# Attention value products in two 64-row halves of the keys, one accumulator set, scores three groups ahead

## The chip, the cores and the metric

The kernel runs on the 8 cores of one Trainium2 chip. Each core computes one of the 8 sequences of the batch, and no core waits for another. The metric is device microseconds of the slowest core; less is better.

## The reference, cut to what matters

One encoder layer: a convolution branch and a differential-attention branch read the same normalised input, and one output projection joins them. The change lies in the attention: 4 heads, and for each head two softmaxes over the same values, of which the second is subtracted.

```python
def block(qblk):                      # 128 queries; here the kernel takes 256 at a time
    s1 = jnp.einsum("bhqd,bhkd->bhqk", qblk[0], k1).astype(jnp.float32) * scale
    s2 = jnp.einsum("bhqd,bhkd->bhqk", qblk[1], k2).astype(jnp.float32) * scale
    w = jax.nn.softmax(s1, axis=-1) - lam * jax.nn.softmax(s2, axis=-1)
    return jnp.einsum("bhqk,bhke->bhqe", w.astype(v.dtype), v)
...
o = rmsnorm(o, head_g) * jnp.asarray(1.0 - lam_init, dtype=o.dtype)
```

Sequence 2048, query and key width 64 for each of the two softmaxes, value width 128, in bfloat16 with float32 sums.

## The kernel before, in words

The program is written out by hand: each engine has its own list of instructions, and semaphores order them. Stages follow each other: input norm and projections, convolution, the pointwise projection (L284), the attention, and the output projection with the final norm (L343, L606, L611).

The attention works in **rounds**. A round `r` is one head and 256 queries; there are 4 x 8 = 32. A round has 8 **groups** `g`, each with 256 of the 2048 keys, so there are 256 groups. A group is:

- **scores** (L297, TensorE): 4 matmuls of 64 rows by 256 columns, for two key tiles and the two softmaxes `j`. The two `j` use the upper and the lower 64 rows of the array and write different banks of `PA`. `PA` holds two groups, so `scores(g)` waits until the exponentials of group `g-2` are done (L293).
- **exp** (L410, ScalarE): one instruction over 128 x 1024 scores, from `PA` to `Eb` in bfloat16. It waits for the scores (L407) and for a free `Eb` buffer (L409).
- **value products** (`pv`, L315, TensorE): 8 matmuls with all 128 rows (128 keys) and 129 columns; the last column is the sum of the weights. They add into `PB` over the whole round.

`PB` has two accumulator sets of two banks, `st = r % 2`. The first value product of a round waits until the drain of the round two before has read its set (L309); all of them wait for the exponentials (L310). TensorE's order is scores(0), scores(1), and then for each `g` scores(g+2), pv(g).

After the 8th group of a round VectorE drains the set (`drain`): reciprocals of the sums (L562), the factor of the second softmax (L564), one product for the first (L565) and two fused multiply-adds for the second (L570), all read from `PB`. After every odd round GpSimd squares (L697), VectorE sums (L577), GpSimd forms the reciprocal root (L703, L706), VectorE scales (L584), and GpSimd multiplies by the gate (L709). VectorE takes its instructions in order, so what it does for an odd round stands ahead of the next drain.

SP's queue loads the residual input (`xr`, 16 tiles) during the attention, transposes the gated result for the output projection and stores the output tiles. The output projection takes 16 tiles; tiles 0 to 11 need the first three quarters of the transposed result, tiles 12 to 15 the last.

Of the kernel before, what the change touches and what calls it, by code (L numbers as in the profile page):

```python
# [6 lines left out]
F32 = mybir.dt.float32  # L7
# [21 lines left out]
NG_ITERS = 32 * NP  # L29


def build():
# [75 lines left out]
    Eb, _ = sb("Eb", [128, 3, 2, 512], BF16, at=Z_at + 16384)  # L108
    at_t, _ = sb("at_t", [128, 2, 4, 128], F32, at=Z_at + 22528)
    at_o, _ = sb("at_o", [128, 2, 4, 128], F32, at=Z_at + 26624)  # L110
# [3 lines left out]
    junk5, _ = sb("junk5", [128, D], BF16, at=Z_at + 38912)  # L114
    xr_at = ([Z_at + 4096 * i for i in range(4)] + [Z_at + 30720, Z_at + 34816, W_at, W_at + 4096, Wc_at, Wc_at + 4096]
             + [u2_at + 4096 * i for i in range(3)] + [QT_at + 4096 * i for i in range(3)])
    xr = [sb("xr%d" % t, [128, D], F32, at=xr_at[t])[0] for t in range(NT)]
# [14 lines left out]
    d_xq = [sem("d_xq%d" % i) for i in range(3)]  # L132
# [32 lines left out]
    def prog_pe():  # L165
# [159 lines left out]
        scores(1)  # L325
        for g in range(NG_ITERS):
            if g + 2 < NG_ITERS:
                scores(g + 2)
            pv(g)

        def out_tile(t):
# [5 lines left out]
            if t in (2, 3):  # L337
                pe.wait_ge(s_dr, 145 + 5 * t)
# [14 lines left out]
    def prog_act():  # L353
# [52 lines left out]
        for g in range(NG_ITERS):  # L406
            act.wait_ge(s_sc, g + 1)  # L407
            if g >= 3:
                act.wait_ge(s_pv, g - 2)  # L409
            act.activation(out=Eb[:, g % 3, :, :], in_=PA[:, 2 * (g % 2):2 * (g % 2) + 2, :], func=AF.Exp,  # L410
                           scale=0.125).then_inc(s_e, 1)
# [37 lines left out]
    def prog_dve():  # L449
# [103 lines left out]
        def drain(r):  # L553
            st, sr, hh = r % 2, r // 2, r % 2
            rb = sr % 2
            Ov = PB[:, 2 * st:2 * st + 2, :].rearrange("p b (j c) -> p b j c", j=2)
# [8 lines left out]
            dve.tensor_tensor(out=at_o[:, rb, 2 * hh:2 * hh + 2, :], in0=Ov[:, :, 0, 0:128],  # L565
# [3 lines left out]
            for q2 in range(2):  # L569
                dve.scalar_tensor_tensor(out=at_o[:, rb, 2 * hh + q2, :], in0=Ov[:, q2, 1, 0:128],  # L570
# [29 lines left out]
        def residual(t):  # L600
            dve.wait_ge(s_po, t + 1)
            if t == 0:
                dve.wait_ge(d_xr, 16 * 13)
            if t >= 13:
                dve.wait_ge(d_xq[t - 13], 16)
# [15 lines left out]
        dve.wait_ge(d_xq[2], 16)  # L621
# [97 lines left out]
    def prog_sp():  # L719
# [41 lines left out]
        for t in range(6, 13):  # L761
            load_xr(t, d_xr)
# [9 lines left out]
        for t in range(13, NT):  # L772
            load_xr(t, d_xq[t - 13])
        transpose_yb(3)
        for t in range(NT - 1):
            sp.wait_ge(s_out, t + 1)
            sp.dma_start(out=ov[t // 4, t % 4], in_=xr[t][:]).then_inc(d_o, 16)
# [5 lines left out]
        sp.wait_ge(d_o, 16 * 17)  # L783
# [89 lines left out]
```

## Time and profile before

| | |
|---|---|
| runs | 579.48, 581.39, 582.44 us; median 581.39 |
| profiled execution, slowest core (core 6) | span 579.7 us; the other cores 574.6 to 579.0 |
| median above that span | 1.7 us |
| busy share over the whole span | TensorE 95%, ScalarE 60%, VectorE 45%, GpSimd 26% |
| attention on core 6 | first exp starts at 278.0 us, last at 515.6 us |

The span runs from the first to the last instruction of one profiled execution. A matmul's end in the profile is modelled and includes its way through the array, so matmuls overlap in the rows, and a busy TensorE says little about how fast it goes. A row of the timeline merges instructions of one kind: its start, the time from the first's start to the last's end, and their count.

### The profile page before, as it was taken

The numbers are of one execution on the slowest core, as the hardware profiler recorded it, in microseconds if no ns is written. First come the engines' busy times: TensorE is split into PE (matmuls) and PEld (weight loads), VectorE is DVE, ScalarE is ACT, GpSimd is POOL, SyncE is SP. The second block draws the span as 40 slices with busy tenths as digits, with TensorE's granted clock in tenths as the row PEclk, the third lists the DMA queues.
The fourth block names the chain that finished last, engine by engine and source line by source line (L and its number), as shares of the span: only waits on it lengthen the run. The fifth ranks groups of instructions, "written<-read, shape, count | busy, mean of one in ns | idle before, by whom it ended". The sixth has DMA issues, their size and how long they took to land.

```text
span 579.7 us, 12937 instructions; the slowest of 8 cores (574.6 to 579.7 us)
## 1 busy us (share of the span) xinstructions
PE 547.9 (95%) x4754; PEld 297.9 (51%) x4784; DVE 260.3 (45%) x475; ACT 346.6 (60%) x461; POOL 152.2 (26%) x164
## 2 busy tenths in 40 slices
PE   0799999999999999999989999999999999999995
PEld 0355444444444444444556666666666666664442
DVE  1477121353357896595323332222233333337766
ACT  2464211221100022692879999999999999964444
POOL 2232000046667876000012222222222222221000
PEclk9999999999999999999989999999999999999998
DMA  8976946150307358005891000000000001144334
GB/s 162 283 246 103 213 107 110 36 92 1 74 0 158 85 89 107 0 1 167 181 231 80 3 1 2 2 3 3 1 2 3 1 3 38 38 139 154 146 145 181
DMA packets 25052, 49.15 MB, mean 85 GB/s; under 512 B 11936, under 2 KB 16160, under 8 KB 23712
## 3 DMA queue, kind: packets, MB, share of 16 engines
q1 hardware_dynamic: 21440, 36.73, 21.0%
q0 software_dynamic: 3264, 11.54, 12.9%
q8 instruction: 40, 0.66, 0.5%
q14 instruction: 20, 0.16, 0.1%
q10 hardware_dynamic: 288, 0.07, 0.1%
HBM read 43.07 MB, written 8.39 MB: 89 GB/s over the span
## 4 chain that ended last, share of the span: by engine, by line
PE 55%; ACT 34%; issue 6%; DMA 3%; DVE 1%; ACTq 1%; POOL 0%; DVEq 0%; POOLq 0%
ACT Eb L410 33%; PE PA L196 24%; PE PA L203 10%; PE PA L343 5%; PE PB L241 5%; PE PB L343 4%; DMA wsl<-w_in 3%; PE PB L315 2%; PE PA L284 1%; PE PB L284 1%; PE PA L297 1%; PE PB L173 1%; ACTq L409 1%; PE PB L247 1%; PE PB L249 0%
## 5 line engine op out<-in xcount | busy, mean ns | idle before, releaser
L410 ACT ACTIVATE Eb<-PA 128x1024 bf16<-128x1024 f32 x256 | 235.6, 1119 | 15.3 <-PE PA L297 15.1
L315 PE MATMUL PB<-Vg,Eb 128*128 128x129 bf16 x2048 | 161.6, 222 | 2.2 <-issue 1.9
L315 PEld LDWEIGHTS PB<-Vg,Eb 128*128 128x128 bf16 x2048 | 117.0, 98 | 56.5 <-issue 56.4
L196 PE MATMUL PA<-hT,wsl 128*128 128x512 bf16 x628 | 137.7, 379 | 0.6
L297 PE MATMUL PA<-QT,KT 64*128 64x256 bf16 x1024 | 101.3, 272 | 1.5 <-ACT Eb L410 1.1
L196 PEld LDWEIGHTS PA<-hT,wsl 128*128 128x128 bf16 x640 | 62.6, 98 | 75.7 <-issue 0.4
L203 PE MATMUL PA<-wsl,hT 128*128 128x512 bf16 x241 | 57.3, 387 | 5.3 <-DMA wsl<-w_in 3.6
L562 DVE RECIPROCAL small<-PB 128x4 f32<-128x4 f32 x32 | 5.8, 183 | 117.6 <-PE PB L315 117.6
L697 POOL TENSOR_TENSOR at_t<-at_o 128x512 f32<-128x512 f32 x16 | 16.6, 1039 | 152.3 <-DVE at_o L570 152.3
L297 PEld LDWEIGHTS PA<-QT,KT 64*128 64x128 bf16 x1024 | 36.4, 93 | 30.3 <-issue 3.4
L387 ACT ACTIVATE csq<-cT 128x512 bf16<-128x512 f32 x16 | 10.1, 630 | 58.8 <-DVE cT L529 57.0
L203 PEld LDWEIGHTS PA<-wsl,hT 128*128 128x128 bf16 x248 | 23.7, 99 | 33.1 <-issue 8.1
L681 POOL TENSOR_TENSOR yt<-rA 128x512 bf16<-128x512 f32 x16 | 29.2, 1826 | 29.2 <-DVE rB L520 26.7
L377 ACT ACTIVATE thb<-PA 128x512 f32<-128x512 f32 x16 | 9.6, 597 | 44.0 <-PE PA L196 44.0
L241 PE MATMUL PB<-u,Wc 128*128 128x512 bf16 x141 | 33.3, 379 | 0.6 <-DVE cT L529 0.3
L415 ACT ACTIVATE junk<-xr 128x1024 bf16<-128x1024 f32 x15 | 15.8, 1056 | 29.5 <-DVE xr L606 29.5
L381 ACT ACTIVATE sga<-PA 128x512 bf16<-128x512 f32 x16 | 9.4, 597 | 40.0 <-PE PA L196 39.9
L681 POOL TENSOR_TENSOR yt<-rB 128x512 bf16<-128x512 f32 x16 | 30.8, 1923 | 0.0
L492 DVE SCALAR_TENSOR_TENSOR uT<-thb,PA 128x512 bf16<-128x512 f32 x16 | 11.0, 688 | 43.9 <-PE PA L196 41.1
L584 DVE SCALAR_TENSOR_TENSOR at_o<-at_o,small,hgB 128x128 f32<-128x128 f32 x64 | 18.2, 348 | 25.9 <-POOL small L706 25.9
L343 PE MATMUL PB<-wout,hT 128*128 128x512 bf16 x125 | 28.1, 379 | 0.2
L343 PE MATMUL PA<-wout,hT 128*128 128x512 bf16 x125 | 28.0, 379 | 0.2
(90 smaller groups left out, 487.4 us busy)
## 6 DMA issues: line engine op xcount, KB each, us to landing
xf<-x SPq DMA_DIRECT2D x16, 512.0 KB, 20.5
xr<-x SPq DMA_DIRECT2D x16, 512.0 KB, 9.6
out<-xr SPq DMA_DIRECT2D x15, 512.0 KB, 2.6
wsl<-w_in POOLq DMA_DIRECT2D x7, 1024.0 KB, 11.7
u<-uT SPq DMA_DIRECT2D x32, 64.0 KB, 4.0
QT<-yt SPq DMA_DIRECT2D x16, 128.0 KB, 5.9
KT<-yt SPq DMA_DIRECT2D x16, 128.0 KB, 2.3
wpw<-w_pw POOLq DMA_DIRECT2D x4, 512.0 KB, 7.0
```

The lines of the kernel that those rows point to most:

```text
L196: ins = pe.matmul(PA[:, g % 4, :], lhsT=wsl[:, slot, dt, col * 128:(col + 1) * 128], rhs=hT[:, dt, tc * 512:(tc + 1) * 512], start=(dt == ...
L203: ins = pe.matmul(PA[:, g % 4, :], lhsT=hT[:, dt, tt * 128:(tt + 1) * 128], rhs=wsl[:, slot, dt, :], start=(dt == 0), stop=(dt == 7))
L241: ins = pe.matmul(PB[:, g % 2, :], lhsT=Wc[:, g % 4, b, :], rhs=u2[:, g, b:b + TAU], start=(b == 0), stop=(b == NBL - 1))
L284: ins = pe.matmul(acc[:, j, :], lhsT=wpw[32 * j:32 * j + 32, g, et * 128:(et + 1) * 128], rhs=sT[32 * j:32 * j + 32, g, :], start=(g == 0) ...
L297: ins = pe.matmul(PA[:, 2 * (g % 2) + j, kp * 256:(kp + 1) * 256], lhsT=KT[64 * j:64 * j + 64, h, kt * 128:(kt + 1) * 128], rhs=QT[64 * j: ...
L315: ins = pe.matmul(PB[:, 2 * st + q2, j * 256:j * 256 + 129], lhsT=Eb[:, g % 3, j, kp * 256 + q2 * 128:kp * 256 + (q2 + 1) * 128], rhs=Vg[: ...
L343: ins = pe.matmul(acc[:, a + hf, :], lhsT=yT[:, ft, t * 128:(t + 1) * 128], rhs=wout[:, ft, hf * 512:(hf + 1) * 512], start=(ft == 0), sto ...
L410: act.activation(out=Eb[:, g % 3, :, :], in_=PA[:, 2 * (g % 2):2 * (g % 2) + 2, :], func=AF.Exp, scale=0.125).then_inc(s_e, 1)
L415: act.activation(out=junk5[:], in_=xr[t][:], func=AF.Square, accum_out=small[:, SS5 + t:SS5 + t + 1]).then_inc(s_f, 1)
L584: ins = dve.scalar_tensor_tensor(out=at_o[:, rb, i, :], in0=at_o[:, rb, i, :], scalar=small[:, RSA + 4 * rb + i:RSA + 4 * rb + i + 1], in1 ...
L681: pool.tensor_tensor(out=o, in0=i0, in1=i1, op=op).then_inc(s_add, 1)
L697: pool.tensor_tensor(out=at_t[:, rb, :, :], in0=at_o[:, rb, :, :], in1=at_o[:, rb, :, :], op=ALU.mult).then_inc(s_sq, 1)
```

## The change

Each value product is cut into two matmuls of 64 rows (the upper and the lower 64 keys of the tile), issued one after the other into different banks, so a group has 16 in place of 8. The upper and lower halves need all four banks of `PB`, so there is one accumulator set in place of two. After the last group of a round VectorE copies the lower half to a new buffer `ob`, adds the upper half to it, and drains from `ob`. The first value product of a round waits (new semaphore `dve_free`) until that addition of the round before is done. Scores are issued three groups ahead in place of two, and `Eb` has 5 buffers in place of 3; `PA` still holds two groups. To make room, 14 residual tiles are held in place of 16; two are loaded again from SP's queue after the first two stores.

```diff
+NE = 5
+NXR = 14
...
-    Eb, _ = sb("Eb", [128, 3, 2, 512], BF16, at=Z_at + 16384)
+    Eb, _ = sb("Eb", [128, NE, 2, 512], BF16, at=Z_at + 16384)
+    ob, _ = sb("ob", [128, 2, 2, 130], F32, at=Z_at + 34816)
...
         def pv(g):
             r, p = g // NP, g % NP
-            h, st = r // 8, r % 2
-            if p == 0 and r < 2:
-                pe.wait_ge(s_ya, 14 + 2 * r)
-            if p == 0 and r >= 2:
-                pe.wait_ge(s_dr, 5 * (r - 1))
+            h = r // 8
+            if g == 0:
+                pe.wait_ge(s_ya, 16)
+            if p == 0 and r > 0:
+                pe.wait_ge(s_dc, 2 * r)
             pe.wait_ge(s_e, g + 1)
             for kp in range(2):
                 kt = 2 * p + kp
                 for j in range(2):
                     for q2 in range(2):
-                        ins = pe.matmul(PB[:, 2 * st + q2, j * 256:j * 256 + 129],
-                                        lhsT=Eb[:, g % 3, j, kp * 256 + q2 * 128:kp * 256 + (q2 + 1) * 128],
-                                        rhs=Vg[:, kt, h, 0:129], start=(kt == 0 and j == 0), stop=(kt == NT - 1),
-                                        skip_group_check=True)
+                        for a in range(2):
+                            ins = pe.matmul(PB[:, 2 * a + q2, j * 256:j * 256 + 129],
+                                            lhsT=Eb[64 * a:64 * a + 64, g % NE, j,
+                                                    kp * 256 + q2 * 128:kp * 256 + (q2 + 1) * 128],
+                                            rhs=Vg[64 * a:64 * a + 64, kt, h, 0:129], start=(kt == 0 and j == 0),
+                                            stop=(kt == NT - 1), skip_group_check=True)
             ins.then_inc(s_pv, 1)
...
         scores(0)
         scores(1)
+        scores(2)
         for g in range(NG_ITERS):
-            if g + 2 < NG_ITERS:
-                scores(g + 2)
+            if g + 3 < NG_ITERS:
+                scores(g + 3)
             pv(g)
...
-            if g >= 3:
-                act.wait_ge(s_pv, g - 2)
+            if g >= NE:
+                act.wait_ge(s_pv, g - NE + 1)
...
             dve.wait_ge(s_pv, 8 * r + 8)
+            if r > 0:
+                dve.wait_ge(s_dr, 5 * r)
+            dve.tensor_copy(out=ob[:, :, :, 0:129], in_=lower).then_inc(s_dc, 1)
+            dve.wait_ge(s_dc, 2 * r + 1)
+            dve.tensor_tensor(out=ob[:, :, :, 0:129], in0=upper, in1=ob[:, :, :, 0:129],
+                              op=ALU.add).then_inc(s_dc, 1)
             if hh == 0 and sr >= 2:
                 dve.wait_ge(s_tail, sr - 1)
-            dve.reciprocal(out=zr, in_=Ov[:, :, :, 128]).then_inc(s_dr, 1)
+            dve.wait_ge(s_dc, 2 * r + 2)
+            dve.reciprocal(out=zr, in_=ob[:, :, :, 128]).then_inc(s_dr, 1)
...
+            if t in (3, 4):
+                sp.wait_ge(d_ot[t - 3], 16)
+                load_xr(NXR + t - 3, d_xq[t])
```

TensorE at the boundary from the second to the third round, before. `L297` are scores, `L315` value products; the semaphores in brackets are what the first matmul of a piece waits for (`act_exp` counts finished exponentials, `dve_drain` the steps of the drains). The row with `dve_drain` is the third round's first value product, and the four pieces after it are the next scores and value products.

```order
L297 MATMUL PA<-QT,KT 128x256 [waits act_exp]
L297 MATMUL PA<-QT,KT 128x256 x3
L315 MATMUL PB<-Vg,Eb 128x129 [waits dve_drain,act_exp]
L315 MATMUL PB<-Vg,Eb 128x129 x7
L297 MATMUL PA<-QT,KT 128x256 [waits act_exp]
```

TensorE at the boundary from the first to the second round, now (`L302` are scores, `L321` value products, `dve_free` counts the copies and additions of the merge).

```order
L302 MATMUL PA<-QT,KT 128x256 [waits act_exp]
L302 MATMUL PA<-QT,KT 128x256 x3
L321 MATMUL PB<-Vg,Eb 128x129 [waits dve_free,act_exp]
L321 MATMUL PB<-Vg,Eb 128x129 x15
L302 MATMUL PA<-QT,KT 128x256 [waits act_exp]
```

The piece of value products has 16 matmuls in place of 8, and its wait is for the addition of the round just ended, not for a drain of the round before that; the next scores stand behind it in the queue as before.

VectorE at one drain, before (`L562` to `L570`; `pe_pv` counts finished groups of value products).

```order
L562 RECIPROCAL small<-PB 128x4 [waits pe_pv]
L564 TENSOR_SCALAR small<-small 128x2 [waits dve_drain]
L565 TENSOR_TENSOR at_o<-PB,small 128x256
L570 SCALAR_TENSOR_TENSOR at_o<-PB,small,at_o 128x128 [waits dve_drain]
L570 SCALAR_TENSOR_TENSOR at_o<-PB,small,at_o 128x128
```

VectorE at one drain, now (`L571` and `L573` are the merge).

```order
L571 COPY ob<-PB 128x4x129 [waits pe_pv,dve_drain]
L573 TENSOR_TENSOR ob<-PB,ob 128x4x129 [waits dve_free]
L578 RECIPROCAL small<-ob 128x4 [waits dve_free]
L580 TENSOR_SCALAR small<-small 128x2 [waits dve_drain]
L581 TENSOR_TENSOR at_o<-ob,small 128x256
L586 SCALAR_TENSOR_TENSOR at_o<-ob,small,at_o 128x128 [waits dve_drain]
L586 SCALAR_TENSOR_TENSOR at_o<-ob,small,at_o 128x128
```

Two instructions over 516 elements stand ahead of the reciprocal, and only they read `PB`; the five others now read `ob`.

## Rows read from the trace of the kernel before

**Rows 1.** Cores: span and mean granted TensorE clock.
```profile
core 1: 578.1 us, clock 0.998
core 6: 579.7 us, clock 0.994
die 0 (median of its cores): 577.3 us, clock 0.998
die 1 (median of its cores): 576.6 us, clock 0.995
```

**Rows 2.** Stretches of core 6: length, busy time of each engine, granted clock, DMA share.
```profile
297.00:516.80 219.80, 219.22 (x2872) 142.65 (x2869) 67.77 (x225) 219.54 (x239) 50.96 (x60) 1.00 0.09 24
```

**Rows 3.** Timeline of ScalarE, 413 to 440 us: exponentials in a row.
```profile
411.87 28.64 ACT L410 ACTIVATE Eb<-PA 128x1024 bf16<-128x1024 f32 x31
```

**Rows 4.** Timeline of all engines, 294 to 299 us, after a pause of TensorE.
```profile
294.23 1.02 ACT L410 ACTIVATE Eb<-PA 128x1024 bf16<-128x1024 f32 x1 [2.19 <-PE PA L297]
...
294.99 0.61 PE L297 MATMUL PA<-QT,KT 64*128 64x256 bf16 x4
...
295.75 1.02 ACT L410 ACTIVATE Eb<-PA 128x1024 bf16<-128x1024 f32 x1 [0.50 <-PE PA L297]
...
296.50 0.39 PE L297 MATMUL PA<-QT,KT 64*128 64x256 bf16 x4
...
296.82 0.63 PE L315 MATMUL PB<-Vg,Eb 128*128 128x129 bf16 x8
297.05 2.85 ACT L410 ACTIVATE Eb<-PA 128x1024 bf16<-128x1024 f32 x3 [0.27 <-PE PA L297]
297.38 0.11 PEld L297 LDWEIGHTS PA<-QT,KT 64*128 64x128 bf16 x4
297.38 0.39 PE L297 MATMUL PA<-QT,KT 64*128 64x256 bf16 x4
...
298.26 0.39 PE L297 MATMUL PA<-QT,KT 64*128 64x256 bf16 x4
```

**Rows 5.** Timeline around 352 us: two exponentials, and the scores released by the second.
```profile
350.29 2.06 ACT L410 ACTIVATE Eb<-PA 128x1024 bf16<-128x1024 f32 x2
...
352.49 0.39 PE L297 MATMUL PA<-QT,KT 64*128 64x256 bf16 x4
```

**Rows 6.** Timeline around 408 us: end of a round, start of its drain.
```profile
407.06 0.63 PE L315 MATMUL PB<-Vg,Eb 128*128 128x129 bf16 x8
...
407.86 0.18 DVE L562 RECIPROCAL small<-PB 128x4 f32<-128x4 f32 x1 [1.28 <-PE PB L315]
...
408.15 0.23 DVE L564 TENSOR_SCALAR small<-small 128x2 f32<-128x2 f32 x1
```

**Rows 7.** VectorE by line and shape: busy us, mean ns of one.
```profile
L565 DVE TENSOR_TENSOR at_o<-PB,small 128x256 f32<-128x256 f32 x32 | 13.4, 418 | 0.0
...
L529 DVE TENSOR_SCALAR cT<-PB,colv 128x512 f32<-128x512 f32 x16 | 12.0, 748 | 8.3 <-PE PB L241 8.3
...
L516 DVE TENSOR_TENSOR rB<-PA,sinT 128x512 f32<-128x512 f32 x16 | 10.9, 680 | 0.0
```

**Rows 8.** TensorE's two waits ahead of a round's value products (duration, start).
```profile
L309 PEldq EVENT_SEMAPHORE  x1: 51/51/51, 400.2 to 400.2; - x1
...
L310 PEldq EVENT_SEMAPHORE  x1: 51/51/51, 400.3 to 400.3; - x1
```

**Rows 9.** Timeline of TensorE: 32-row matmuls of L284, full ones of L343.
```profile
273.77 3.82 PE L284 MATMUL PB<-sT,wpw 32*128 32x512 bf16 x64
...
517.56 6.85 PE L343 MATMUL PA<-wout,hT 128*128 128x512 bf16 x31
```

**Rows 10.** Pauses of TensorE and the clock after: core 1, then core 6.
```profile
292.09 0.51 PE L315 MATMUL PB<-Vg,Eb 128*128 128x129 bf16 x6 [1.38 <-issue]
...
292.00:296.00 4.00, 3.91 (x54) 2.61 (x54) 0.53 (x3) 2.92 (x4) 0.00 (x0) 1.00 0.99 173
...
292.83 0.70 PE L315 MATMUL PB<-Vg,Eb 128*128 128x129 bf16 x6 [1.87 <-issue]
...
294.00:296.00 2.00, 2.00 (x19) 1.39 (x18) 0.00 (x0) 1.27 (x2) 0.00 (x0) 0.50 1.05 174
```

**Rows 11.** Timeline of VectorE, 400 to 408 us: first and last step after an odd round.
```profile
400.30 0.18 DVE L562 RECIPROCAL small<-PB 128x4 f32<-128x4 f32 x1 [5.71 <-PE PB L315]
...
405.45 1.14 DVE L584 SCALAR_TENSOR_TENSOR at_o<-at_o,small,hgB 128x128 f32<-128x128 f32 x4 [1.62 <-POOL small L706]
```

**Rows 12.** First and last exp; TensorE's and VectorE's work after the attention.
```profile
L410 ACT ACTIVATE Eb<-PA x256: 1017/1138/1141, 278.0 to 515.6; 128x1024 bf16<-128x1024 f32 x128
...
L343 PE MATMUL PA<-wout,hT x125: 379/379/379, 517.6 to 565.5; 128*128 128x512 bf16 x125
...
523.81 2.35 DVE L606 TENSOR_TENSOR xr<-PA,xr 128x1024 f32<-128x1024 f32 x2
```

More of the change, by code:

```diff
@@ L113, in build @@
     fgB, _ = sb("fgB", [128, D], F32, at=u2_at + 12288)
-    junk5, _ = sb("junk5", [128, D], BF16, at=Z_at + 38912)
-    xr_at = ([Z_at + 4096 * i for i in range(4)] + [Z_at + 30720, Z_at + 34816, W_at, W_at + 4096, Wc_at, Wc_at + 4096]
+    junk5, _ = sb("junk5", [128, D], BF16, at=Z_at + 36928)
+    xr_at = ([Z_at + 4096 * i for i in range(4)] + [Wc_at, Wc_at + 4096, W_at, W_at + 4096]
              + [u2_at + 4096 * i for i in range(3)] + [QT_at + 4096 * i for i in range(3)])
-    xr = [sb("xr%d" % t, [128, D], F32, at=xr_at[t])[0] for t in range(NT)]
+    xr = [sb("xr%d" % t, [128, D], F32, at=xr_at[t % NXR])[0] for t in range(NT)]
     PA = nc.alloc_psum_tensor("PA", [128, 4, 512], F32)
@@ L131, in build @@
     d_xr, d_o = sem("d_xr"), sem("d_out")
-    d_xq = [sem("d_xq%d" % i) for i in range(3)]
+    d_xq = [sem("d_xq%d" % i) for i in range(5)]
+    d_ot = [sem("d_ot%d" % i) for i in range(2)]
+    s_dc = sem("dve_free")
     s_xtp, s_pj, s_cm, s_sm, s_pw, s_sc, s_pv, s_po = [
@@ L336, in out_tile @@
                 pe.wait_ge(s_e, NG_ITERS)
-            if t in (2, 3):
-                pe.wait_ge(s_dr, 145 + 5 * t)
+            if t == 2:
+                pe.wait_ge(s_dc, 64)
             if t >= 4:
@@ L407, in prog_act @@
             act.wait_ge(s_sc, g + 1)
-            if g >= 3:
-                act.wait_ge(s_pv, g - 2)
-            act.activation(out=Eb[:, g % 3, :, :], in_=PA[:, 2 * (g % 2):2 * (g % 2) + 2, :], func=AF.Exp,
+            if g >= NE:
+                act.wait_ge(s_pv, g - NE + 1)
+            act.activation(out=Eb[:, g % NE, :, :], in_=PA[:, 2 * (g % 2):2 * (g % 2) + 2, :], func=AF.Exp,
                            scale=0.125).then_inc(s_e, 1)
@@ L553, in drain @@
         def drain(r):
-            st, sr, hh = r % 2, r // 2, r % 2
+            sr, hh = r // 2, r % 2
             rb = sr % 2
-            Ov = PB[:, 2 * st:2 * st + 2, :].rearrange("p b (j c) -> p b j c", j=2)
+            lower, upper = [PB[:, 2 * a:2 * a + 2, :].rearrange("p b (j c) -> p b j c", j=2)[:, :, :, 0:129]
+                            for a in range(2)]
             zr = small[:, ZR + 8 * rb + 4 * hh:ZR + 8 * rb + 4 * hh + 4].rearrange("p (b j) -> p b j", j=2)
@@ L569, in drain @@
             for q2 in range(2):
-                dve.scalar_tensor_tensor(out=at_o[:, rb, 2 * hh + q2, :], in0=Ov[:, q2, 1, 0:128],
+                dve.scalar_tensor_tensor(out=at_o[:, rb, 2 * hh + q2, :], in0=ob[:, q2, 1, 0:128],
                                          scalar=nzc[:, q2:q2 + 1], in1=at_o[:, rb, 2 * hh + q2, :], op0=ALU.mult,
@@ L602, in residual @@
             if t == 0:
-                dve.wait_ge(d_xr, 16 * 13)
-            if t >= 13:
-                dve.wait_ge(d_xq[t - 13], 16)
+                dve.wait_ge(d_xr, 16 * 11)
+            if t >= 11:
+                dve.wait_ge(d_xq[t - 11], 16)
             dve.tensor_tensor(out=xr[t][:].rearrange("p (a c) -> p a c", a=2), in0=acc_of(t),
@@ L620, in prog_dve @@
         dve.wait_ge(s_po, NT)
-        dve.wait_ge(d_xq[2], 16)
+        dve.wait_ge(d_xq[4], 16)
         dve.tensor_tensor(out=xr[last][:, 0:512], in0=acc_of(last)[:, 0, :], in1=xr[last][:, 0:512],
@@ L760, in prog_sp @@
         sp.wait_ge(s_pw, 4)
-        for t in range(6, 13):
+        for t in range(6, 11):
             load_xr(t, d_xr)
@@ L771, in prog_sp @@
         sp.wait_ge(s_sc, NG_ITERS)
-        for t in range(13, NT):
-            load_xr(t, d_xq[t - 13])
+        for t in range(11, NXR):
+            load_xr(t, d_xq[t - 11])
         transpose_yb(3)
@@ L776, in prog_sp @@
             sp.wait_ge(s_out, t + 1)
-            sp.dma_start(out=ov[t // 4, t % 4], in_=xr[t][:]).then_inc(d_o, 16)
+            sp.dma_start(out=ov[t // 4, t % 4], in_=xr[t][:]).then_inc(d_ot[t] if t < 2 else d_o, 16)
+            if t in (3, 4):
+                sp.wait_ge(d_ot[t - 3], 16)
+                load_xr(NXR + t - 3, d_xq[t])
         ol = ov[3, 3]
@@ L782, in prog_sp @@
         sp.dma_start(out=ol[:, 512:1024], in_=xr[NT - 1][:, 512:1024]).then_inc(d_o, 16)
-        sp.wait_ge(d_o, 16 * 17)
+        sp.wait_ge(d_o, 16 * 15)
     prog_pe()
```

6 lines of the change are left out of this document (3 added, 3 removed).

## The prediction, made before the changed kernel was timed

> **What bounds the kernel now.** I read the spans of the cores first [rows 1]: the cores agree within 1%, so one of them, core 6, can stand for all. The stretches come next. From 297 to 516.8 us ScalarE is busy 219.54 of 219.80 us and TensorE 219.22 [rows 2]; the attention is this stage, 41% of the span, and which of the two full engines sets its pace has to be read from the timeline, since a matmul's end is modelled.
>
> ScalarE: 31 exponentials in a row take 28.64 us from the first start to the last end [rows 3]. The last one alone lasts 1.14 us, the longest form [rows 12], so they follow each other every (28.64 - 1.14) / 30 = 0.917 us. TensorE: after a pause it runs as fast as it can, and scores start at 296.50, 297.38 and 298.26 [rows 4], one group every 0.88 us. It needs 0.88, ScalarE 0.917: the stage runs at ScalarE's pace, and TensorE has 0.04 us to spare per group. 256 x 0.917 = 234.7 us is the stage's floor; from 278.0 to 515.6 plus the last exp it took 238.7 [rows 12], so at most 4 us could be won here by a faster TensorE.
>
> **The change, part by part.**
>
> *Value products.* In TensorE's 0.88 us the value products start 0.32 us after the scores, and the next scores 0.56 us after them [rows 4]. The 8 products themselves advance by (0.63 - 0.22) / 7 = 0.058 us each, where 0.22 is the tail of one, 0.45 us for 8; two pairs of 64-row scores of 256 columns take about 0.22 us. The rest, 0.10 us on either side, stands where the array goes from 64 rows to 128 and back. With 64-row products throughout it should go. Are two 64-row products as quick as one of 128 rows? No row shows 129 columns in pairs. Four 32-row matmuls side by side do: 64 of 512 columns take 3.82 us, 0.06 us each, where full ones take 6.85 / 31 = 0.22 [rows 9]. That bounds the pair from below: 0.057 us. Weight loads for 64 rows issue four in 0.11 us [rows 4], 16 in less than the 0.45. From above, the two would go one after the other, 0.113 us (a rival, below). I take 0.057: pairs of scores in this very loop overlap already. A group is then 0.22 + 0.45 = 0.67 us of TensorE, 0.21 less than now. Worth nothing by itself, as ScalarE's 0.917 covers it.
>
> The Trainium skill ("TensorEngine Tiling (Array Packing)", Key Properties) states that changing the tiling mode drains TensorE. The 0.10 us on either side agree. By that rule alone 512 changes of 0.10 us would go, 51 us, if TensorE set the pace.
>
> *The merge and the one set.* Now the round's end. Call the last group of a round 7 and the next ones 8 to 12, and let time 0 be the end of exp 8. TensorE's order is scores 10, products 7, scores 11, products 8, scores 12. Scores 10 wait for exp 8, because `PA` holds two groups. The steps:
>
> 1. Scores 10 start 0.14 after the exp they wait for: 350.29 + 2.06 = 352.35, and 352.49 [rows 5]. Products 7 follow 0.22 later and end 0.63 after that [rows 4]: 0.99.
> 2. VectorE starts 0.17 after the last product: 407.06 + 0.63 = 407.69, and 407.86 [rows 6]; that reciprocal has two waits, as the copy will. 1.16.
> 3. The copy of 516 elements. Nothing like it is in the rows as a copy. Above: 0.748 us for 512 elements from `PB` with one scalar; below: 0.418 for 256; nearest: 0.680 for 512 from `PA` [rows 7]. I take 0.69 for 516. 1.85.
> 4. The addition waits for it: a dependent VectorE instruction starts 0.11 after the end (407.86 + 0.18 = 408.04, and 408.15) [rows 6]. Then 0.69 again, bounds as above. 2.65.
> 5. TensorE's two waits stand 0.1 us apart even when both are met [rows 8], then the 0.14 of step 1: products 8 start at 2.90.
> 6. Products 8 take 0.45, scores 12 behind them 0.39 [rows 4]: 3.74.
> 7. Exp 12 starts 0.15 after its scores (294.99 + 0.61 = 295.60, and 295.75) and ends 1.02 later [rows 4]: 4.91.
>
> At its own pace ScalarE would end exp 12 at 4 x 0.917 = 3.67. It has exps 9, 10 and 11 to do meanwhile, and runs dry for 4.91 - 3.67 = 1.24 us. The third group of lead does not help: scores 11 still need exp 9, as two groups is what `PA` holds, and products 7 now stand behind scores 10, one exp later than before. After the stall TensorE (0.67) catches up within a group, so the loss neither grows nor is won back. It comes 31 times: 38.4 us.
>
> Bounds: both instructions at 0.418 make it 0.70 a round, 22 us; both at 0.748, and pairs at 0.066 (the products count twice in the chain), 1.5 a round, 46 us.
>
> On this the skill has a rule that speaks against the change: the same page, PSUM Bottleneck, says that tiling speeds up TensorE but not the evacuation of PSUM, which can become the bottleneck. The rows agree; by the rule, the sum is a loss in each round, as worked out above.
>
> *VectorE behind the merge.* An odd round's chain from the reciprocal to the end of the scaling takes 405.45 + 1.14 - 400.30 = 6.29 us [rows 11]. Now it starts at 2.76 and ends at 9.05; the next copy is due 8 x 0.917 + 1.24 + 1.16 = 9.73 later than time 0. It fits, by 0.7 us. If rounds stayed at 7.33 us it would not: the copy would be due at 8.49 and be late by 0.6.
>
> *Five `Eb` buffers.* ScalarE's wait for a buffer is for products five groups back, done long before: nothing.
>
> *Residual tiles.* Two loads (tiles 14 and 15) move behind the stores of tiles 3 and 4 in SP's queue, each after a wait for a store issued about 10 us earlier. The output stage issues 16 tiles over 517.6 us to beyond 565 [rows 12], so tile 14 is wanted some 25 us later than its load is issued. Nothing. The last drain ends 1.5 us later, so the first residual addition (523.81) comes at 525.3; TensorE is by then two tiles ahead of it and needs its bank only for tile 4, at 531: nothing.
>
> *More instructions.* TensorE gets 2048 more matmuls and as many loads. Covered by its 0.25 us of slack per group, except where it pauses by itself, waiting for nothing that the profile shows, as it did for 1.38 and 1.87 us [rows 10]; one more such pause would be 1 to 2 us, which lies within the range.
>
> **Sum.** The profiled execution's 579.7 us plus 38.4 is 618.1; its span lies 1.7 below the median of the runs, so the run is predicted at 581.4 + 38.4 = 619.9: 620 us. By the bounds of the merge, 603 to 628; with 0.2 us less in the waits, which I read from few rows, 597; with pairs at 0.08 us, 632.
>
> **Rivals.**
>
> *The lead covers the merge (faster).* If TensorE takes products 7 early enough, or VectorE's merge is short enough, ScalarE never runs dry and the stage falls to its floor of 234.8 us: 3.9 less on core 6, 577.5. It decides at a chain 1.24 us shorter, that is, both VectorE instructions together in 0.14 us in place of 1.38. For it: exps 9 to 11 give ScalarE 2.75 us of work while TensorE stands. Against it: every row of VectorE.
>
> *TensorE sets the pace after all (faster).* If ScalarE could go much faster than 0.917 and only follows TensorE, a round is 8 x 0.67 plus a pause: from the last product's last column (0.16 before its modelled end) to products 8, less scores 11: 0.16 + 0.17 + 0.69 + 0.11 + 0.69 + 0.25 - 0.22 = 1.85, 7.21 us against 7.33 now. 31 x 7.21 + 5.36 = 229: 5.8 less, 575.6. This is what the rule on the drain would make of the change. Against it: 0.917 holds through 31 exponentials while TensorE has shown 0.88.
>
> *The clock falls in the pause (slower still).* TensorE will stand from 1.45 (end of scores 11) to 2.90, 1.45 us in each round. A pause of 1.38 us on core 1 left the granted clock at 1.00 (2.4 GHz); after 1.87 us on core 6 it was 0.50 (1.2 GHz) for the stretch from 294 to 296 [rows 10]. Price of one fall, from the exps at 294.23, 295.75 and 297.05 [rows 4]: 2.82 - 2 x 0.917 = 0.99 us. In every round: 31 us more, 650; in half of them 635.
>
> *The pairs go in turn.* Then 16 products take 0.90, a group 1.12, TensorE sets the pace, and a round is 8 x 1.12 + 1.85 = 10.8 us: 31 x 10.8 + 9.0 = 344 against 234.7, 691 us. Against it the overlapping pairs of scores.
>
> **How the numbers follow.** Forecast as summed 0.66; clock 0.14; pairs in turn 0.06; lead covers 0.05; TensorE's pace 0.05; something else that leaves the time where it is 0.04. Range 597 to 652: the forecast's bounds and the clock's cases, leaving out 0.20. The forecast's own range is 597 to 632. Half a per cent (2.9 us) is about what a measurement of this kernel can tell from no change; slower by more 0.86, faster by more 0.10, within 0.04.
>
> **What the profile after will show.** Right: each 8th exponential with an idle of about 1.1 to 1.3 us ahead of it, ended by scores; TensorE idle some 1.4 us ahead of the first products of a round, ended by VectorE's addition; a copy and an addition of about 0.69 us each, 32 times; the seven other exponentials 0.917 apart; products following scores by 0.22 and not 0.32. The first step to look at is the chain from the last product to the first of the next round: 1.9 us. Wrong: exponentials without gaps at the round's end, or closer than 0.917; a copy far below 0.69; the granted clock at 0.50 in many rounds; products of one group over 0.6 us.

## The result: 631.6 us, slower by 8.6%

The changed kernel took 631.59 us in the median (629.11 to 633.00), the kernel before 581.37 beside it: 1.0862 times the time, with an interval of 1.0829 to 1.0894. Predicted were 620 and a range of 597 to 652. The direction and the place were right; the size was 12 us short. Some executions take longer because the cores of one die, or of both, show a lower granted clock; the medians here and below are of the others, and where a profiled execution was such a one, its undisturbed cores are read.

Spans of the cores first, as in [rows 1]. All cores lost alike, and the granted clock, 0.994 to 0.999 before, is lower on all of them:

```profile
core 1: 630.6 us, clock 0.970
core 6: 626.6 us, clock 0.976
die 0 (median of its cores): 627.8 us, clock 0.981
die 1 (median of its cores): 626.9 us, clock 0.977
```

The groups of the page (busy us and mean ns of one; idle time of the engine before them and what ended it), and the queue for instructions (packets, MB, share), which had 40 packets before:

```profile
q8 instruction: 56, 0.92, 0.6%
...
L418 ACT ACTIVATE Eb<-PA 128x1024 bf16<-128x1024 f32 x256 | 240.3, 1045 | 60.4 <-PE PA L302 60.2
L321 PE MATMUL PB<-Vg,Eb 64*128 64x129 bf16 x4096 | 172.7, 225 | 50.9 <-ACT Eb L418 40.7
...
L571 DVE COPY ob<-PB 128x516 f32<-128x516 f32 x32 | 22.3, 696 | 117.9 <-PE PB L321 117.9
```

ScalarE, which hardly ever waited [rows 2], now waits 60 us for scores, of which 11.4 stand ahead of the first exponential as before, and TensorE 51 us ahead of value products. Where they wait, the exponentials by themselves tell; all instructions of their line on core 1, first and last start, then what ended the idle time before them (us, times):

```profile
L418 ACT ACTIVATE Eb<-PA x256: 1017/1042/1092, 278.3 to 566.5; 128x1024 bf16<-128x1024 f32 x128
...
  PE PA L302: 60.2, 49
```

The first starts 0.5 us later than before on this core (277.8), and the span ends 64.1 us after the last one's start, as before (578.1 - 514.0). All but 0.5 us of the loss lies in the attention. One boundary between two rounds on core 1, in the timeline (start, us, engine, line; idle before and what ended it):

```profile
402.68 0.40 PE L302 MATMUL PA<-QT,KT 64*128 64x256 bf16 x4
...
402.89 0.63 PE L321 MATMUL PB<-Vg,Eb 64*128 64x129 bf16 x16
...
403.59 0.40 PE L302 MATMUL PA<-QT,KT 64*128 64x256 bf16 x4
403.70 0.69 DVE L571 COPY ob<-PB 128x516 f32<-128x516 f32 x1 [0.72 <-PE PB L321]
404.50 0.70 DVE L573 TENSOR_TENSOR ob<-PB,ob 128x516 f32<-128x516 f32 x1
...
405.45 0.63 PE L321 MATMUL PB<-Vg,Eb 64*128 64x129 bf16 x16 [1.46 <-ACT Eb L418]
...
405.90 0.40 PE L302 MATMUL PA<-QT,KT 64*128 64x256 bf16 x4
...
406.45 7.44 ACT L418 ACTIVATE Eb<-PA 128x1024 bf16<-128x1024 f32 x8 [1.17 <-PE PA L302]
```

The last products of a round end at 403.52. The copy and the addition follow, the first products of the next round start 0.25 us after the addition's end (405.20), the scores queued behind them 0.45 later, and ScalarE has run dry for 1.17 us. The row names an exponential as what ended TensorE's idle time, but the exp it needs was long done: the row of ScalarE before ends at 406.45 - 1.17 = 405.28, three exponentials (2.75 us) after it. VectorE's addition is the wait that came last. This is also where a row's label must be read with care: the 40.7 us on the page under "ACT Eb" are VectorE's.

ScalarE alone, later on the same core, shows how regular this is:

```profile
441.16 7.44 ACT L418 ACTIVATE Eb<-PA 128x1024 bf16<-128x1024 f32 x8 [1.17 <-PE PA L302]
450.31 1.02 ACT L418 ACTIVATE Eb<-PA 128x1024 bf16<-128x1024 f32 x1 [1.71 <-PE PA L302]
451.60 6.75 ACT L418 ACTIVATE Eb<-PA 128x1024 bf16<-128x1024 f32 x7 [0.27 <-PE PA L302]
...
459.53 7.44 ACT L418 ACTIVATE Eb<-PA 128x1024 bf16<-128x1024 f32 x8 [1.17 <-PE PA L302]
...
468.14 7.44 ACT L418 ACTIVATE Eb<-PA 128x1024 bf16<-128x1024 f32 x8 [1.17 <-PE PA L302]
```

From 459.53 to 468.14 is a round of 8.61 us: 8 x 0.917 = 7.33 and 1.28 lost. The round from 450.31 is longer: it began with 1.71 us idle and one more gap of 0.27. There the clock had fallen. Stretches of core 1 (length, busy us of PE, PEld, DVE, ACT and POOL, granted clock, DMA share):

```profile
440.00:446.00 6.00, 5.37 (x137) 4.67 (x139) 1.35 (x5) 4.84 (x6) 0.00 (x0) 1.00 0.01 3
446.00:452.00 6.00, 4.47 (x79) 3.97 (x81) 2.93 (x8) 4.02 (x5) 1.04 (x1) 0.74 0.02 4
```

From the ends of all exponentials I worked out what each round takes over 8 x 0.917 us. An undisturbed round loses 1.27 to 1.28; from the fifth round on, 3 to 5 rounds of each core lose 2.2 to 2.4 instead, each with such a fall, to 0.50 (1.2 GHz). The second and third rounds lose up to 7.6 us, which the prediction did not price so high. TensorE on core 1 there:

```profile
296.37 0.41 PE L321 MATMUL PB<-Vg,Eb 64*128 64x129 bf16 x8
301.03 0.62 PE L321 MATMUL PB<-Vg,Eb 64*128 64x129 bf16 x8 [4.25 <-issue]
...
302.23 1.02 ACT L418 ACTIVATE Eb<-PA 128x1024 bf16<-128x1024 f32 x1 [4.34 <-PE PA L302]
```

In the middle of one group's 16 products, which share all their waits, TensorE stands for 4.25 us on nothing that the profile shows, while the DMA engines are full (share 0.97 from 294 to 298 us, 0.85 from 298 to 302). Before, such pauses lasted 1.38 and 1.87 us [rows 10].

### The profile page after: what moved, and what is told of

Read it like the earlier page. It is cut to its first block, busy times and chain, and to the rows that moved or that the text cites. A ratio compares the mean times of both kernels' runs of the same rounds, so it can differ in the third digit from the quotient of the medians.

```text
span 630.6 us, 17223 instructions; the slowest of 8 cores (623.6 to 630.6 us)
## 1 busy us (share of the span) xinstructions
PE 535.9 (85%) x6832; PEld 331.2 (53%) x6832; DVE 304.9 (48%) x539; ACT 351.4 (56%) x461; POOL 152.2 (24%) x164
## 4 chain that ended last, share of the span: by engine, by line
PE 58%; ACT 27%; issue 10%; DMA 3%; DVE 1%; ACTq 1%; POOL 0%; DVEq 0%; POOLq 0%
ACT Eb L418 26%; PE PA L201 22%; PE PA L208 9%; PE PB L321 7%; PE PA L351 4%; PE PB L246 4%; PE PB L351 4%; PE PA L302 3%; DMA wsl<-w_in 3%; PE PA L289 1%; PE PB L289 1%; PE PB L178 1%; ACTq L417 1%; PE PB L252 0%; PE PB L254 0%
## 5 line engine op out<-in xcount | busy, mean ns | idle before, releaser
L418 ACT ACTIVATE Eb<-PA 128x1024 bf16<-128x1024 f32 x256 | 240.3, 1045 | 60.4 <-PE PA L302 60.2
L321 PE MATMUL PB<-Vg,Eb 64*128 64x129 bf16 x4096 | 172.7, 225 | 50.9 <-ACT Eb L418 40.7
L321 PEld LDWEIGHTS PB<-Vg,Eb 64*128 64x128 bf16 x4096 | 150.7, 99 | 61.7 <-issue 59.6
L302 PE MATMUL PA<-QT,KT 64*128 64x256 bf16 x1024 | 107.2, 283 | 16.7 <-ACT Eb L418 7.5
L571 DVE COPY ob<-PB 128x516 f32<-128x516 f32 x32 | 22.3, 696 | 117.9 <-PE PB L321 117.9
L302 PEld LDWEIGHTS PA<-QT,KT 64*128 64x128 bf16 x1024 | 41.6, 98 | 42.4 <-issue 42.1
```

What stands on the lines that cost most here:

```text
L302: ins = pe.matmul(PA[:, 2 * (g % 2) + j, kp * 256:(kp + 1) * 256], lhsT=KT[64 * j:64 * j + 64, h, kt * 128:(kt + 1) * 128], rhs=QT[64 * j: ...
L321: ins = pe.matmul(PB[:, 2 * a + q2, j * 256:j * 256 + 129], lhsT=Eb[64 * a:64 * a + 64, g % NE, j, kp * 256 + q2 * 128:kp * 256 + (q2 + 1) ...
L418: act.activation(out=Eb[:, g % NE, :, :], in_=PA[:, 2 * (g % 2):2 * (g % 2) + 2, :], func=AF.Exp, scale=0.125).then_inc(s_e, 1)
L571: dve.tensor_copy(out=ob[:, :, :, 0:129], in_=lower).then_inc(s_dc, 1)
```

## The experiments

The theory: with one accumulator set the first products of a round wait for VectorE's merge, and 31 such waits cost 38 to 40 us. Against it stood the rivals on the lead, on the clock and on the products themselves. The rest of 50 us had to be found.

**Two ahead.** The scores' lead as before, nothing else.

```diff
-        scores(2)
...
-            if g + 3 < NG_ITERS:
-                scores(g + 3)
+            if g + 2 < NG_ITERS:
+                scores(g + 2)
```

> The changed kernel with scores issued two groups ahead in place of three; all else as changed (split products, one set, merge, five buffers). Theory (the stall is the chain from a round's last products over the merge to the next round's first products, and the third group of lead only puts both ends one exp later): no difference, a stall of 1.28 us in each of 31 rounds as now, 626 to 637 us, ratio to before 1.077 to 1.095. Rival (the longer lead hides 0.92 us of each merge, and without it the stall is 2.2 us): about 660 us, ratio 1.135.

Measured 629.54 us, 1.0839 (1.0809 to 1.0869), rounds that lose 1.27 us. The two intervals overlap: the third group of lead is worth nothing that these runs can tell.

**Copy only.** The addition is taken out, with its two waits.

```diff
             dve.tensor_copy(out=ob[:, :, :, 0:129], in_=lower).then_inc(s_dc, 1)
-            dve.wait_ge(s_dc, 2 * r + 1)
-            dve.tensor_tensor(out=ob[:, :, :, 0:129], in0=upper, in1=ob[:, :, :, 0:129],
-                              op=ALU.add).then_inc(s_dc, 1)
```

> The changed kernel without the addition of the upper half: it leaves out the upper 64 keys of each tile from the result, so only its time counts. TensorE's work is unchanged; the merge is one VectorE instruction in place of two. Theory (the chain): 0.70 + 0.10 = 0.80 us off the stall of 1.28, so 0.48 us times 31, 15 us over the floor; with the early pauses 597 to 608 us, the changed kernel being at 631.6. Rival (the split products or TensorE's clock cost the time, and the merge is a small part): 620 us or more.

Measured 603.05 us, 1.0366 (1.0335 to 1.0396). Undisturbed rounds lose 0.475 us, 0.80 less than with the addition, which is its 0.70 and the 0.10 ahead of it. One boundary on core 3:

```profile
401.02 0.70 DVE L571 COPY ob<-PB 128x516 f32<-128x516 f32 x1 [5.44 <-PE PB L321]
...
401.97 0.63 PE L321 MATMUL PB<-Vg,Eb 64*128 64x129 bf16 x16 [0.66 <-DVE ob L571]
...
402.97 7.44 ACT L418 ACTIVATE Eb<-PA 128x1024 bf16<-128x1024 f32 x8 [0.37 <-PE PA L302]
```

0.80 us less of merge are 0.80 us less of stall. TensorE's pause is now 0.66 us and not 1.46, and no core shows a fall of the clock after the third round.

**One set with whole products.** The kernel before, with 128-row products, no merge, and one accumulator set: the first product of a round waits for the drain of the round just ended.

```diff
-            h, st = r // 8, r % 2
+            h, st = r // 8, 0
...
-            if p == 0 and r >= 2:
-                pe.wait_ge(s_dr, 5 * (r - 1))
+            if p == 0 and r >= 1:
+                pe.wait_ge(s_dr, 5 * r)
```

> The kernel before with one accumulator set: whole 128-row products, no merge, two groups ahead, each round's first product waits for the drain of the round just ended. Theory (one set is the price, whatever the tiles): products 7 end at 0.14 + 0.32 + 0.63 = 1.09, the drain takes 0.17 + 1.56, products 8 start 0.25 later at 3.07, then 0.56 + 0.39 + 0.15 + 1.02 = 5.19 against 3.67, a stall of 1.5 us: 46 us, 620 to 636 us, as slow as the changed kernel without a single split product. Rival (the 64-row tiles themselves are slower): under 590 us.

Measured 647.21 us, 1.1136 (1.1100 to 1.1171): above what I gave. The undisturbed round was right (1.46 and 1.53 us lost), but the clock fell 8 to 19 times on each core, at some 1.35 us each: such a round loses 2.8 to 3.2. On core 0 an undisturbed boundary, on core 3 one with a fall:

```profile
473.12 0.61 PE L315 MATMUL PB<-Vg,Eb 128*128 128x129 bf16 x8 [1.62 <-DVE at_o L570]
...
474.22 7.62 ACT L410 ACTIVATE Eb<-PA 128x1024 bf16<-128x1024 f32 x8 [1.43 <-PE PA L297]
```

```profile
402.15 0.94 PE L315 MATMUL PB<-Vg,Eb 128*128 128x129 bf16 x8 [1.62 <-DVE at_o L570]
...
403.79 1.02 ACT L410 ACTIVATE Eb<-PA 128x1024 bf16<-128x1024 f32 x1 [1.97 <-PE PA L297]
```

So the lost second set costs this much by itself, without any 64-row product. The early rounds of this kernel lose almost nothing beyond their stall and such falls, though the loads run as before (one round of core 2 loses 1.1 us more): on core 0 the first three boundaries have 1.36, 1.41 and 1.37 us idle.

```profile
287.62 7.47 ACT L410 ACTIVATE Eb<-PA 128x1024 bf16<-128x1024 f32 x8 [1.36 <-PE PA L297]
296.51 7.44 ACT L410 ACTIVATE Eb<-PA 128x1024 bf16<-128x1024 f32 x8 [1.41 <-PE PA L297]
305.31 7.44 ACT L410 ACTIVATE Eb<-PA 128x1024 bf16<-128x1024 f32 x8 [1.37 <-PE PA L297]
```

**Another order.** The changed kernel with its merge, but TensorE's order is such that it has scores to do while VectorE merges: no products behind the first two scores after a round's end, then one and a half groups of them behind each of the next four. VectorE's scaling of an odd round (`head_norm`) moves behind the next merge.

```diff
+        for k in range(NG_ITERS):
+            scores(k)
+            products([2, 2, 0, 0, 3, 3, 3, 3][k % 8] if k >= 2 else 0)
```

> The changed kernel with another order on TensorE: no products behind the second and third scores of a round, then one and a half groups of products behind each of the next four scores, and two groups' lag at a round's end; the scaling of an odd round moved behind the next merge on VectorE. The same instructions, the same one set and merge. Theory (the stall is a matter of what stands between the last products of a round and the first of the next): products 7 then follow exp 7, the merge ends at 0.07 + 0.17 + 1.49 = 1.73, before products 8 are due at 2.2, and ScalarE never runs dry at a round's end: the stage at its floor of 234.7 us plus the pauses of the first rounds, 576 to 586 us. Rival (the merge's cost, or the clock falling because TensorE is less busy, comes back elsewhere): over 600 us.

Measured 592.4 us, 1.0189 (1.0160 to 1.0219). The mechanism held, the number did not: no round after the third loses 1.28 or more, and one row of core 3 has 17 exponentials without a gap that shows, across two boundaries. What is left, 10 to 14 us on each core, lies mostly in the second and third rounds, where TensorE pauses again inside a group's products (core 1, the second fence), and in small steps later (core 3, the second row of the first):

```profile
395.41 15.96 ACT L426 ACTIVATE Eb<-PA 128x1024 bf16<-128x1024 f32 x17
...
410.78 0.44 PE L321 MATMUL PB<-Vg,Eb 64*128 64x129 bf16 x9 [0.49 <-issue]
```

```profile
294.27 0.73 PE L321 MATMUL PB<-Vg,Eb 64*128 64x129 bf16 x19
298.75 0.51 PE L321 MATMUL PB<-Vg,Eb 64*128 64x129 bf16 x5 [3.76 <-issue]
```

That raised a second theory: with twice as many products TensorE's stream of instructions comes late while loads are under way. Eight kernels move the loads, fill the pause, or both.

**Loads spread**, on the reordered kernel, on before and on the changed one: a residual tile each round, and the output weights after half of the rounds.

```diff
-        for t in range(6):
-            load_xr(t, d_xr)
         sp.wait_ge(s_pw, 4)
-        for t in range(6, 11):
+        for t in range(11):
+            sp.wait_ge(s_pv, 16 + 8 * t)
             load_xr(t, d_xr)
...
+            if sr == 8:
+                pool.dma_start(out=wout[:], in_=w_out.rearrange("p (ft d) -> p ft d", ft=8)).then_inc(d_wout, 16)
```

> The reordered kernel of the run before, with the loads of the residual tiles and of the output weights spread over the attention's later rounds, in place of all being under way between 264 and 300 us. Theory (what is left over the kernel before are the pauses of TensorE in the first three rounds, up to 3.8 us, which come while the DMA engines are full, and which double the matmuls make longer): rounds 0 to 2 lose under 1 us in place of 7 to 10, and the time is 582 to 588 us. Rival (the pauses belong to the stage's start, whatever the loads): 590 us or more.

Measured 590.7 us, 1.0144 (1.0118 to 1.0169), not what I gave but the rival's number. The rival's reason does not hold: on cores 0 to 3 the second and third rounds lose under 1 us now, and the two rounds in which the weights are loaded lose 5 to 6 together. The loss moved with the load.

> The kernel before with the same spread of the loads, and nothing of the change. Theory: its own pause of 1.4 to 2.2 us around 290 us goes as well, and the clock's fall after it: 1 to 4 us less, 576.5 to 579.8 us, ratio 0.993 to 0.998. Rival: the same as before within 0.2%.

Measured 577.49 us, 0.9927 (0.9908 to 0.9947). All the exponentials of core 1 and what ScalarE waited for:

```profile
L410 ACT ACTIVATE Eb<-PA x256: 1018/1139/1141, 278.5 to 513.6; 128x1024 bf16<-128x1024 f32 x128
...
  PE PA L297: 12.2, 2
```

One of the two waits is the 11.4 us ahead of the first exp; the stage takes its floor and 0.6 to 2.6 us on the cores. This version beats both kernels.

> The changed kernel with the same spread of the loads. Theory (the 10 us by which the change lost more than 31 stalls of 1.28 us are for the most part these early pauses and the clock's falls after them): 8 to 10 us less than the changed kernel, 618 to 626 us, ratio 1.064 to 1.076, and each of the first rounds loses 1.28 us like the others. Rival (the stall itself is larger in early rounds, or the late falls of the clock are most of it): 628 us or more.

Measured 628.32 us, 1.0788 (1.0754 to 1.0822), 2 us above what I gave and at the rival's number. The second and third rounds lose 1.21 and 1.27, so their excess is gone and the rival's first reason with it; on some cores the round with the weights' load loses up to 6.2, and the late falls of the clock, its second reason, are still there.

**The pause filled.** The changed kernel; the scores of each round's fourth group, which stand ahead of its first products, are computed six times over, so that TensorE works through its wait.

```diff
-            for kp in range(2):
+            for kp in list(range(2)) * (6 if p == 3 else 1):
```

> The changed kernel, where the scores ahead of a round's first products are computed six times into the same bank in place of once, so that TensorE stands for about 0.35 us in place of 1.46 us at a round's end; the chain over the merge is untouched. Theory (the granted clock falls in 3 to 6 of the later rounds of a core because TensorE stands so long, at 1.0 to 1.1 us each): no fall between 310 us and the end of the attention on most cores, each of those rounds loses 1.28 us, 624 to 629 us, 3 to 5 less than the changed kernel. Rival (the falls come from something else): as many falls, 630 to 633 us.

Measured 625.61 us, 1.0755 (1.0724 to 1.0785), 6 us less than the changed kernel although it does more. After the third round no core shows a fall, and a round loses 1.27 (a few 1.33 to 1.63). Stretches of core 1, first of the changed kernel, then of this one:

```profile
400.00:500.00 100.00, 77.96 (x1824) 65.23 (x1825) 40.65 (x107) 85.13 (x92) 19.32 (x23) 0.97 0.01 3
```

```profile
400.00:500.00 100.00, 89.38 (x2100) 75.77 (x2098) 41.26 (x108) 87.88 (x94) 19.21 (x23) 1.00 0.01 3
```

TensorE busy through the pause keeps the clock at 1.00 (2.4 GHz); TensorE idle in it does not. That is the clock's rival, in a tenth to a fifth of the rounds.

**Both, and the weights in eight pieces**, on the changed kernel; and the pieces on the reordered kernel and on before.

```diff
-            if sr == 8:
-                pool.dma_start(out=wout[:], in_=w_out.rearrange("p (ft d) -> p ft d", ft=8)).then_inc(d_wout, 16)
+            if 2 <= sr < 10:
+                pool.dma_start(out=wout[:, sr - 2, :], in_=w_out[:, (sr - 2) * D:(sr - 1) * D]).then_inc(d_wout, 16)
```

> The changed kernel with both side effects taken away: the loads spread out, the output weights' load cut into eight pieces over eight pairs of rounds, and the six-fold scores in the pause. Theory (the whole loss is 31 stalls of 1.28 us, plus the clock's falls, plus pauses of TensorE while DMA engines are full): what is left is 39.6 us over the kernel before with its loads spread (577.5), 615 to 620 us, ratio 1.058 to 1.068, with 1.28 us lost in every round and no fall of the clock. Rival (a fourth part that I have not seen): 623 us or more.

Measured 625.44 us, 1.0748 (1.0718 to 1.0777): missed. The pauses did not go; they moved into three rounds (the ninth, eleventh and thirteenth) in which a piece of the weights and a residual tile meet. Core 6, again within one group's products:

```profile
341.44 0.67 POOL L733 DMA_DIRECT2D wout<-w_out  x1
...
345.99 0.46 PE L321 MATMUL PB<-Vg,Eb 64*128 64x129 bf16 x10
349.37 0.51 PE L321 MATMUL PB<-Vg,Eb 64*128 64x129 bf16 x6 [2.92 <-issue]
```

> The reordered kernel with the loads spread and the output weights in eight pieces. Theory (the 4 to 6 us that it lost in its 21st round came with the one load of the output weights): no round loses more than 1.1 us, 5 us less than the run with one load, 582 to 587 us; not under the kernel before, as TensorE's short pauses of 0.1 to 0.9 us remain. Rival: 589 us or more.

Measured 585.18 us, 1.0058 (1.0040 to 1.0077). The best of the kernels with 64-row products, still slower than before; its stage takes 5.8 to 7.7 us over the floor, mostly in steps of 0.1 to 1.2 us spread over the rounds; one round of core 6, in which the clock fell, loses 2.2, which I had not expected of any.

> The kernel before with the loads spread and the output weights in eight pieces. Theory (that kernel lost only 0.6 to 2.6 us over its floor with one load): 576.5 to 578 us, the same as with one load within 0.2%. Rival (the pieces cost GpSimd or the queues something): 579 us or more.

Measured 578.1 us, 0.9942 (0.9923 to 0.9962), 0.1 us above what I gave and the same as the spread with one load of the weights within 0.2%.

**No loads in the attention.** The filled kernel, with all loads issued after the last scores. Its whole time has the loads laid bare; only the stage counts.

```diff
         pool.wait_ge(s_pw, 4)
-        pool.dma_start(out=wout[:], in_=w_out.rearrange("p (ft d) -> p ft d", ft=8)).then_inc(d_wout, 16)
...
-        for t in range(6):
-            load_xr(t, d_xr)
...
         sp.wait_ge(s_sc, NG_ITERS)
+        for t in range(11):
+            load_xr(t, d_xr)
```

> The changed kernel with the six-fold scores in the pause, and with no load at all during the attention: residual tiles, final gain and output weights are loaded after the last scores, so the whole time grows by what of these loads stands open behind the attention (roughly 20 to 50 us) and says nothing; what counts is the stage, from the first exponential's start to the last one's, which took 288 us in the changed kernel's trace. Theory (pauses come with the loads, falls of the clock with pauses): 233.7 us of floor plus 31 stalls of 1.28 and about 1 us of small ones, 273.5 to 275.5 us, no fall of the clock and no round with a loss over 1.7 us. Rival (the pauses come from the doubled matmuls alone, with no need of loads): over 277 us, with rounds that lose 2 us and more.

One run, 652.58 us. The exponentials of core 3, and a stretch of core 0:

```profile
L418 ACT ACTIVATE Eb<-PA x256: 1017/1030/1092, 276.5 to 551.3; 128x1024 bf16<-128x1024 f32 x128
```

```profile
300.00:400.00 100.00, 89.25 (x2092) 75.60 (x2088) 41.14 (x108) 88.01 (x94) 20.42 (x24) 1.00 0.01 3
```

The stage is 274.8 us from first to last start, as expected. It takes 41.0 to 41.2 us over the floor on every core, with no fall of the clock and no early pause: the 31 stalls and 1.4 us of small steps. The filled kernel with loads took 45.4 to 48.0.

**What TensorE waits for in the middle of a group.** The traces answer this without a further run. I counted TensorE's instructions up to each pause inside a group, and looked for the last packet of the instruction queue ahead of it. On core 1 of the changed kernel the pauses stand at instructions 3514 and 3769, on core 1 of before at 3514, on cores 1, 2 and 4 of the kernel with the filled pause and the weights in pieces at 6073. From 3514 these are 255 and 2559 further: 256 and 10 x 256, less one. All pauses over 0.2 us in the attention that have no wait for a semaphore ahead of them, 309 in all the traces, stand so: on the cores without lost records each lies within two instructions of a multiple of 256 from the others, which is as near as the count goes. And in 300 of them TensorE goes on 2.2 to 2.9 us after a packet of the instruction queue has started, in the other nine up to 4.2. The long pause of the changed kernel, by the queues' packets from 298 to 300 us (packets, MB, share), and the stretch of 11 us before it, in which that queue has no packet (granted clock, DMA share and GB/s stand last):

```profile
q8 instruction: 1, 0.02, 2.9%
```

```profile
287.00:298.00 11.00, 7.43 (x152) 6.47 (x149) 2.74 (x7) 8.40 (x9) 0.00 (x0) 0.84 1.00 160
```

TensorE stood from 296.8, the packet came at 298.8, after 11 us in which the DMA engines were full, and the matmuls went on at 301.03.

Full DMA engines are not the only way into such a pause. In the reordered kernel, where TensorE has one and a half groups of products in a row, 50 of its 71 such pauses come with a DMA share under 0.1 in the 10 us before them. The 0.49 us at 410.78, shown above, is one of them. They are shorter than the others: the longest is 0.76 us, on core 3 ahead of 343.16, where the DMA share is 0.01 from 330 to 343 us. That the denser order is the reason was not tested.

## Why the prediction was right, and where it was short

*ScalarE's floor.* Right: within a round the exponentials follow each other by 0.917 us (7.44 - 1.02 = 6.42 for seven).

*Faster products win nothing.* Right. Products follow scores by 0.21 us and not 0.32, and the next scores come 0.45 after them: a group takes TensorE 0.66 us where 0.67 was summed. The 0.10 us at each change of rows are gone, and the time did not follow. The rivals "the pairs go in turn" and "TensorE sets the pace" fall with that. That the 0.10 us are gone agrees with the Trainium skill's rule that a change of tiling mode drains TensorE ("TensorEngine Tiling (Array Packing)", Key Properties). A row of 16 products lasts 0.63 us, over the 0.6 that I had named as a sign of being wrong; the sign was badly set, as such a row holds the tail of its last product, and the 8 before had 0.63 as well.

*The chain.* Right within 0.05 us. From the end of a round's last products to the next exp I had 2.90; it took 406.45 - 403.52 = 2.93. The copy and the addition took 0.696 us each (0.69 taken). The stall is 1.277 for 1.24, the sum 39.6 for 38.4. That the chain over the merge makes the stall is shown twice: without the addition it is 0.475; with another order of TensorE's work it is gone. That the price is the single set, whatever VectorE does to free it, is shown by the kernel with one set and no merge, where it is 1.46 to 1.53. The Trainium skill ("TensorEngine Tiling (Array Packing)", PSUM Bottleneck) says that tiling does not speed up the evacuation of PSUM. The trace agrees: here it grew by two instructions of 0.696 us a round.

*The lead.* Right: nothing, with two groups or with three.

*VectorE behind the merge, the `Eb` buffers, the residual tiles, the output stage.* Right: nothing. VectorE waits for the products ahead of every copy (0.72 us at 403.70, where 0.7 was summed), and the 64.1 us behind the last exp are unchanged.

*The clock.* Mis-sized, as a rival with too few cases: I priced falls in every round or in half of them, and left them out of the sum. They come in 3 to 5 of the later rounds of each core, at 1.0 to 1.15 us each (0.99 predicted). The kernel with the filled pause gives an estimate of what falls cost in all: 631.6 - 625.6 = 6.0 us.

*More instructions.* Mis-sized: "one more such pause would be 1 to 2 us". With loads under way the pauses became longer, up to 4.25 us. The filled kernel takes 45.4 to 48.0 us over the floor with loads (46.7 in the middle) and 41.05 without: loads cost it 5.7. Before takes 1.1 to 4.2 over the floor, 2.1 in the middle, of which 0.6 are small steps that do not depend on loads: 1.5. The difference is 4.2 us, an estimate. In this order of TensorE's work it takes both the loads and the instructions: with one set and 8 products a group the early rounds show almost none of it under the same loads, and 16 products without loads show none. And it is the reading of instructions: the pauses stand at multiples of 256 instructions, behind a late packet. The changed kernel has 16 packets more (56 for 40), and its 4096 more matmuls and weight loads are 16 times 256. The Trainium skill ("Runtime: NRT & Kernel Launch", Instruction fetch mechanics) states that an engine's instructions come in blocks of 256 over a DMA queue of its own, at a cost that is mostly hidden. The trace agrees on the blocks (56 packets, 0.92 MB); hidden the cost is not where the DMA engines are full, at up to 4.25 us a block, nor always in the reordered kernel, at up to 0.76 us with a DMA share of 0.01. I had read these pauses in [rows 10] as accidents and not asked what would make them longer.

Together 39.6 for the stalls, 6.0 for the clock, 4.2 for the pauses and 1.4 - 0.6 = 0.8 for small steps make 50.6; measured were 50.2. That they meet within 0.4 is in part luck: the interval of the measured ratio alone is 1.9 us to either side. Luck, too, is that 631.6 still lies in the forecast's own range, whose upper end, 632, was made of a slower merge and slower pairs, and neither came. The step that failed is the end of the sum, where two known weaknesses of a stage that had no slack for them were put into the range instead of being given a value.

## What to carry to other kernels

Before a change gives up a second accumulator set, add up the chain from the last write of the one left to its first write in the next round, with every wait, and see what the bounding engine has to do meanwhile; issuing further ahead does not help where each end of the lead waits on the same buffer, only another order of the queue does. Time saved on an engine that is not the floor comes back as idle time, which here cost a second time through the clock, and more instructions cost where loads fill the DMA engines. The one gain that was found lay there: loads needed only at the end, spread over a stage that had room for them, gave 0.9927 (0.9908 to 0.9947).

## What the runs showed of the hardware

A pause of 1.46 us of TensorE in each round of 8.6 let the granted clock fall now and then, 3 to 5 times in 28 rounds; one of 1.62 us with 128-row products 8 to 19 times in 32; one of 0.66 us not once after the third round. I had priced every round, half of them and, in the sum, none.

A block of 256 instructions of TensorE came over the DMA engines as a packet of its own queue. With the engines full it came late and TensorE stood for up to 4.25 us in the changed kernel, and with the engines nearly idle for up to 0.76 us in the reordered one; splitting the products raised these packets from 40 to 56.

Two 64-row products side by side are as quick as one of 128 rows (16 in 0.63 us, where 8 took 0.63), but the pair is two instructions. Even with the stall gone and the loads spread, the kernel with 64-row products stays 585.18 - 578.14 = 7.0 us behind the one with whole products on the same chip; its pauses, up to 1.1 us, stand at multiples of 256 instructions as well.
